# The first norm of a hybrid encoder step in another order, its sums of squares partly added in pairs on GpSimd

### What is the reference?

```python
h = rmsnorm(x, norm_mix[0])                    # x: 1056 tokens x 1024
q, k, v, r = split(h @ w_gla_in)               # 4 heads, q and k 128 wide each
z = (h @ w_a1) @ w_a2 + b_a                    # rank 16, the gate
log_a = log_sigmoid(z) / 16                    # then sums over time
```

### What was edited?

On TensorE the order is now: turns of tiles 0 to 5, sums of chunks 0 and 1, turns of tiles 6 to 8. The last tile (32 tokens) is turned into one bank and copied by one instruction. The gate rows (the table of small parameters, `prow`) are turned after the gate product of chunk 0, in bank 7; the sums of chunk 2 come after that chunk's q, k and z. For chunks 0 and 2 GpSimd adds the squares in pairs, so that four matmuls do instead of eight; chunk 1 keeps eight. ScalarE does the weight splits between the squares of chunk 0 and those of chunk 1, and the squares of chunk 2 inside the attention. GpSimd does the split of the first weights ahead of the low parts of `h`. The buffer of squares is in two halves, one of them in the place of a weight buffer that is not yet in use.

```diff
--- before.py
+++ after.py
@@ -130,7 +130,8 @@
 
         xs = at("xs", [P, 9, D], R)
         prow = at("prow", [P, 4, P], R + 9 * D)
-        sq0 = at("sq0", [P, KD, TC], R + 9 * D + 12 * P)
+        sq0a = at("sq0a", [P, KD // 2, TC], W)
+        sq0b = at("sq0b", [P, KD // 2, TC], R + 9 * D + 12 * P)
         pmix = at("pmix", [2 * KD, P], R + 9 * D + 12 * P + KD * TC)
         a1raw = at("a1raw", [P, KD * GRANK], R + 8 * T + 19 * DV + 4 * T)
         a1lo = at("a1lo", [P, KD * GRANK], R + 8 * T + 19 * DV + 4 * T, F32R)
@@ -366,6 +367,20 @@
             act.wait_ge(S("norm_ln"), NCH * n + j + 1)
             act.activation(nr[:, tc(j)], nr[:, tc(j)], ACT.Exp, scale=-0.5).then_inc(S("norm_root"), 1)
 
+        def x_squares(act, j, ks):
+
+            act.wait_ge(S("x_turned"), 6 * (j + 1))
+            for k in ks:
+                if j == 1 and k < KD - 2:
+                    act.wait_ge(S("sq0_used"), k // 2 + 1)
+                elif j == 1:
+                    act.wait_ge(S("sum_mm"), 1)
+                elif j == 2 and k < KD - 1:
+                    act.wait_ge(S("sq0_used"), 3 + k + 1)
+                elif j == 2:
+                    act.wait_ge(S("sum_mm"), 2)
+                act.activation(x_square(k), xT[:, k, tc(j)], ACT.Square).then_inc(S("sq0"), 1)
+
         def x_root_act(act, j):
 
             act.wait_ge(S("sum_mm"), j + 1)
@@ -910,21 +925,35 @@
 
         STATE_BANKS = (3, 4)
 
+        def x_sums_paired(pe, j):
+
+            for i in range(KD // 2):
+                pe.wait_ge(S("sq0_pair"), KD // 4 * j + i + 1)
+                pe.matmul(ps[:, j, 0:TC], ones[:, :], x_square(2 * i), start=(i == 0), stop=(i == KD // 2 - 1))\
+                  .then_inc(S("sum_mm" if i == KD // 2 - 1 else "sq0_used"), 1)
+
         def pe_gla(pe):
 
             pe.wait_ge(S("w_lo"), 1)
             for j in range(NCH):
                 pe_gla_t(pe, j)
                 if j == 0:
+                    pe.wait_ge(S("rows"), 17 * 16)
+                    pe.wait_ge(S("x_turned"), 16)
+                    for i in range(4):
+                        last = pe.transpose(ps[:, 7, i * P:(i + 1) * P], prow[:, i, :], ident[:, :])
+                    last.then_inc(S("par_mm"), 1)
                     pe.wait_ge(S("w_lo"), gc(0, 0)[1] + 1)
                 pe_gla_qk(pe, gc(0, 0), 0, j)
                 if j == 0:
                     pe.wait_ge(S("za_sb"), 2)
+                    pe.wait_ge(S("par_sb"), 2)
                     pe.wait_ge(S("x_turned"), 18)
                 pe_gla_z(pe, j, range(GH) if j else range(2))
                 pe_gla_qk(pe, gc(0, 0), 1, j)
                 if j == 0:
                     pe_gla_z(pe, j, range(2, GH))
+                    x_sums_paired(pe, 2)
             with pe.Fori(0, GH - 1) as h:
                 pe_gla_head(pe, h, GLA_DOWN)
                 pe.wait_ge(S("w_lo"), gc(h, 4)[1] + 1)
@@ -955,7 +984,7 @@
             def t_copy(j):
                 act.wait_ge(S("t_mm"), j + 1)
                 if j == 0:
-                    act.wait_ge(S("z_mask"), 4)
+                    act.wait_ge(S("z_mask"), 1)
                 for r_ in (0, 4):
                     last = act.activation(zs[r_ * GRANK:(r_ + 1) * GRANK, tc(j)], ps[0:GRANK, B_BANKS[j], 0:TC], ACT.Copy)
                 last.then_inc(S("t_sb"), 1)
@@ -975,15 +1004,16 @@
                 act.activation(zab[h][:, tc(j)], zab[h][:, tc(j)], ACT.Ln, bias=ones[:, 0:1]).then_inc(S("z_ln"), 1)
 
             t_copy(0)
+            x_squares(act, 2, range(KD))
             norm_out_act(act, 0, [1])
-            x_root_act(act, 2)
             act_gla_qk(act, 1, 0, 0)
             z_abs(0, 0)
             z_abs(0, 1)
-            norm_out_act(act, 0, [2])
             act_gla_qk(act, 2, 1, 0)
             z_abs(0, 2)
             z_abs(0, 3)
+            x_root_act(act, 2)
+            norm_out_act(act, 0, [2])
             t_copy(1)
             for h in range(GH):
                 z_soft(0, h)
@@ -1231,20 +1261,23 @@
             def z_scan(j, h):
                 u = GH * j + h
                 dve.wait_ge(S("z_log"), u + 1)
-                dve.wait_ge(S("z_mask"), 3)
+                dve.wait_ge(S("z_mask"), 4)
                 dve.tensor_tensor_scan(gb[:, h, scan_cols(j)], zcm[:, scan_cols(j)], gb[:, h, scan_cols(j)], 0.0,
                                        ALU.mult, ALU.add).then_inc(S("z_scan"), 1)
 
             low = slice(4 * GRANK, 5 * GRANK)
             dve.wait_ge(S("za_sb"), 1)
             dve.tensor_tensor(zah[low, :], za[low, :], zah[low, :].bitcast(F32), ALU.subtract).then_inc(S("za_sb"), 1)
+            dve.wait_ge(S("par_mm"), 2)
+            dve.tensor_copy(par[:, 0, 2 * KD:P], ps[:, 7, 2 * KD:P])
+            dve.tensor_copy(par[:, 1:4, :], ps[:, 7, P:4 * P].rearrange("p (t c) -> p t c", c=P)).then_inc(S("par_sb"), 1)
             t_low(0)
             norm_out_dve(dve, 0, 0, R_MIX, [1])
             z_min(0, 0)
             z_min(0, 1)
-            norm_out_dve(dve, 0, 0, R_MIX, [2])
             z_min(0, 2)
             z_min(0, 3)
+            norm_out_dve(dve, 0, 0, R_MIX, [2])
             t_low(1)
             for h in range(GH):
                 z_log(0, h)
@@ -1291,15 +1324,24 @@
             pool_split(pool, gc(h, 4), WC)
 
         def pool_gla(pool):
+            def x_pairs(j):
+                for i in range(KD // 2):
+                    pool.wait_ge(S("sq0"), KD * j + 2 * i + 2)
+                    pool.tensor_tensor(x_square(2 * i), x_square(2 * i), x_square(2 * i + 1), ALU.add)\
+                        .then_inc(S("sq0_pair"), 1)
+
+            x_pairs(0)
             pool_split(pool, chunk(0), KD * GRANK, A1)
+            pool_split(pool, gc(0, 0), WC)
             norm_out_pool(pool, 0, [0])
+            pool.wait_ge(S("x_mm"), 2 * (NG + 1))
+            pool.memset(zs[:, :].bitcast(F32), 0.0).then_inc(S("z_mask"), 1)
+            x_pairs(2)
             pool.wait_ge(S("par_mm"), 2)
             pool.memset(zcm[:, :], 1.0).then_inc(S("z_mask"), 1)
-            pool.wait_ge(S("z_mask"), 1)
+            pool.wait_ge(S("z_mask"), 2)
             pool.memset(zcm[:, 0:SEQ].rearrange("p (g t) -> p g t", t=GRP)[:, :, 0:1], 0.0).then_inc(S("z_mask"), 1)
             pool.memset(zcm[:, SEQ:SEQ + 1], 0.0).then_inc(S("z_mask"), 1)
-            pool.memset(zs[:, :].bitcast(F32), 0.0).then_inc(S("z_mask"), 1)
-            pool_split(pool, gc(0, 0), WC)
             norm_out_pool(pool, 0, [1, 2])
             pool_split(pool, gc(0, 1), WC)
             with pool.Fori(0, GH - 1) as h:
@@ -2273,6 +2315,14 @@
             sp_att(sp)
 
 
+        def x_square(k):
+            return (sq0a, sq0b)[k // 4][:, k % 4, :]
+
+        def x_last():
+
+            t0, n = TOK[NG]
+            return xT[:, :, t0:t0 + n], ps[:, 2, 0:KD * n].rearrange("p (k t) -> p k t", t=n)
+
         def x_tile(t, half):
 
             t0, n = TOK[t]
@@ -2397,25 +2447,16 @@
 
             log_exp_table(act)
 
-            def x_squares(j):
-                act.wait_ge(S("x_turned"), 6 * (j + 1))
-                for k in range(KD):
-                    if j and k < KD - 1:
-                        act.wait_ge(S("sq0_used"), (KD - 1) * (j - 1) + k + 1)
-                    elif j:
-                        act.wait_ge(S("sum_mm"), j)
-                    act.activation(sq0[:, k, :], xT[:, k, tc(j)], ACT.Square).then_inc(S("sq0"), 1)
-
-            x_squares(0)
-            x_squares(1)
+            x_squares(act, 0, range(KD))
+            act_split(act, chunk(0), KD * GRANK, A1)
+            act_split(act, chunk(1), WC)
+            x_squares(act, 1, range(4))
             x_root_act(act, 0)
-            act_split(act, chunk(0), KD * GRANK, A1)
+            x_squares(act, 1, range(4, KD))
             norm_out_act(act, 0, [0])
             x_root_act(act, 1)
-            act_split(act, chunk(1), WC)
             act.wait_ge(S("consts_late"), 16 * 5)
             act.activation(zah[:, :], za[:, :], ACT.Copy).then_inc(S("za_sb"), 1)
-            x_squares(2)
             act_gla(act)
             norm_act(act, 1, 1, B_FFN0)
             act.wait_ge(S("state_out"), 32 * GH + 16)
@@ -2434,19 +2475,20 @@
             dve.memset(prow[:, :, :], 0.0).then_inc(S("prow_zero"), 1)
             dve.memset(scrap[:, 1:2], 0.0).then_inc(S("state_out"), 16)
             dve.memset(epsc[:, :], EPS).then_inc(S("down_added"), 2)
-            for t in range(9):
-                for half in range(2):
-                    dve.wait_ge(S("x_mm"), 2 * t + half + 1)
-                    dve.tensor_copy(*x_tile(t, half)).then_inc(S("x_turned"), 1)
-                if t == 5:
-                    dve.wait_ge(S("par_mm"), 1)
-                    dve.tensor_copy(par[:, 0, 0:2 * KD], ps[:, 3, 0:2 * KD]).then_inc(S("par_sb"), 1)
-                    dve.wait_ge(S("par_sb"), 1)
-                    norm_out_dve(dve, 0, 0, R_MIX, [0])
-            dve.wait_ge(S("par_mm"), 2)
-            dve.tensor_copy(par[:, 0, 2 * KD:P], ps[:, 3, 2 * KD:P])
```

(56 more changed lines are left out.)

### Where does the old version spend its time?

How to read it: one execution, slowest core, us unless ns; L and a number is a source line. 1 busy time by engine, 2 the same in 40 slices (tenths; PEclk the granted TensorE clock), 3 DMA queues, 4 the chain that set the end, 5 groups by cost and what they waited for, 6 DMA issues and landing times.

```text
span 2844.8 us, 42034 instructions
## 1 busy us (share of the span) xinstructions
PE 2738.3 (96%) x17250; PEld 2623.2 (92%) x17250; DVE 1182.2 (42%) x2171; ACT 911.9 (32%) x1606; POOL 764.5 (27%) x307
## 2 busy tenths in 40 slices
PE   7899999989999999999999998999999999999999
PEld 5899999989999999999888887889899999999998
DVE  5644343454333333332722436665553333333324
ACT  5432323353111111112435666444531111111111
POOL 3111212154222222222622004222442222222220
PEclk9999999999999999999999999999999999999999
DMA  3011101111111111111113334222011111111112
GB/s 102 17 46 35 34 33 34 36 31 45 45 46 45 45 45 45 45 48 56 50 38 102 132 140 141 65 91 68 10 36 47 48 54 47 45 46 45 45 45 78
DMA packets 156522, 157.08 MB, mean 55 GB/s; under 512 B 15122, under 2 KB 137632, under 8 KB 156208
## 3 DMA queue, kind: packets, MB, share of 16 engines
q1 hardware_dynamic: 153935, 152.20, 16.9%
q10 hardware_dynamic: 2400, 2.10, 0.2%
HBM read 128.12 MB, written 26.15 MB: 54 GB/s over the span
## 4 chain that ended last, share of the span: by engine, by line
PE 86%; DVE 7%; ACT 3%; issue 2%; POOL 1%; DMA 1%; SPq 0%; DVEq 0%; POOLq 0%; ACTq 0%
PE ps L285 24%; PE ps L287 23%; PE ps L286 23%; PE ps L1775 2%; PE ps L816 2%; PE ps L1509 1%; DVE h L394 1%; PE ps L803 1%; PE ps L1759 1%; PE ps L804 1%; PE ps L805 1%; DVE xT L497 1%; DVE aP L1904 1%; DVE fa L682 1%; DVE hl L400 1%
## 5 line engine op out<-in xcount | busy, mean ns | idle before, releaser
L285 PE MATMUL ps<-hh,whi 128*128 128x352 f32 x2664 | 866.6, 325 | 16.8 <-issue 6.1
L287 PE MATMUL ps<-hh,wlo 128*128 128x352 f32 x2664 | 855.0, 321 | 0.0
L286 PE MATMUL ps<-hl,whi 128*128 128x352 f32 x2664 | 854.9, 321 | 0.0
L266 POOL TENSOR_TENSOR wlo<-wraw,whi 128x2048 fp32r<-128x2048 f32 (+1 forms) x82 | 375.7, 4582 | 681.0 <-ACT whi L259 645.4
L285 PEld LDWEIGHTS ps<-hh,whi 128*128 128x128 f32 x2664 | 500.3, 188 | 26.1 <-issue 12.4
L497 DVE TENSOR_TENSOR xT<-xT,ps 128x352 f32<-128x352 f32 x720 | 372.5, 521 | 314.3 <-PE ps L287 313.5
L286 PEld LDWEIGHTS ps<-hl,whi 128*128 128x128 f32 x2664 | 501.4, 188 | 1.1 <-issue 0.2
L287 PEld LDWEIGHTS ps<-hh,wlo 128*128 128x128 f32 x2664 | 500.1, 188 | 0.0
L285 PE MATMUL ps<-fahi,whi 128*128 128x352 f32 x1056 | 343.5, 325 | 4.2 <-DVE xT L497 1.9
L259 ACT ACTIVATE whi<-wraw 128x2048 fp32r<-128x2048 f32 x82 | 157.0, 1915 | 583.4 <-DMA wraw<-w_ffn_in 454.9
L287 PE MATMUL ps<-fahi,wlo 128*128 128x352 f32 x1056 | 341.5, 323 | 0.0
(11 more groups left out here) (290 smaller groups left out, 4137.9 us busy)
## 6 DMA issues: line engine op xcount, KB each, us to landing
wraw<-w_ffn_in SPq DMA_DIRECT2D x88, 512.0 KB, 5.0
wraw<-w_ffn_out SPq DMA_DIRECT2D x44, 512.0 KB, 4.2
wraw<-w_gla_in SPq DMA_DIRECT2D x24, 512.0 KB, 4.8
s_k<-kw SPq DMA_DIRECT2D x8, 784.0 KB, 3.3
akraw<-s_k SPq DMA_DIRECT2D x8, 784.0 KB, 4.4
s_v<-vst SPq DMA_DIRECT2D x8, 768.0 KB, 3.9
av<-s_v SPq DMA_DIRECT2D x8, 768.0 KB, 4.1
s_q<-qw SPq DMA_DIRECT2D x8, 528.0 KB, 2.9
```

The costliest lines, as they stand in the source:

```text
L266: pool.tensor_tensor(lo[:, 0:cols], raw[:, 0:cols], hi[:, 0:cols].bitcast(F32), ALU.subtract).then_inc(S("w_lo"), 1)
L285: nc.tensor.matmul(out, w[0], x[0], start=start, stop=False)
L286: nc.tensor.matmul(out, w[0], x[1], start=False, stop=False)
L287: return nc.tensor.matmul(out, w[1], x[0], start=False, stop=stop)
```

### How long did it take before?

| what | value |
| --- | --- |
| time, median of 3 runs | 2848.82 us (2847.14 to 2850.05) |
| the profiled execution's own time | 2846.8 us |
| its span | 2844.8 us |
| TensorE (PE) busy | 2738.3 us, 96% of the span |
| VectorE (DVE) busy | 1182.2 us, 42% |
| ScalarE (ACT) busy | 911.9 us, 32% |
| GpSimd (POOL) busy | 764.5 us, 27% |
| PE on the chain that ended last | 86% |
| mean granted TensorE clock | 0.99 |

### What did the forecast say?

No engine is full in the first 62 us; the order of the queues holds it. Gate projection 20.5 us sooner, less 2.5 and 0.6 given back, net 17.4, less 0.6 for shared-bank waits: 2832 us, range 2827 to 2838.

### What happened to the run time?

The edit hardly moved the run time (-0.15%).

| kernel | median | runs | lowest to highest |
| --- | --- | --- | --- |
| before | 2846.85 us | 22 | 2843.57 to 2852.64 |
| after | 2842.87 us | 22 | 2833.67 to 2847.36 |

The ratio is 0.9985, with a 95% interval of 0.9979 to 0.9991: faster, but by 4.0 us where 17 were forecast. The profiled execution of after has a span of 2838.9 us, before 2844.8.

What follows compares the result with a forecast made beforehand.

Steps and rivals of the forecast that it cites:

- The new order of the first norm: First stage, before the gate projection: sums and turns back to back on TensorE; gate starts at about 27.5 us, 20.5 sooner.
- What is given back inside the first chunk: First attention chunk: paired sums of chunk 2, 2.5 us, and row transposes, 0.6 us; chunk 1's norm ready near 43 us.
- All later work only moves up, as its loads have landed by then: Everything after the first chunk: runs earlier by the net gain, 17.4 us less 0.6, since its loads have already landed.
- The way to no gain that the prediction named: First stage: slowed GpSimd additions and split delay low parts, TensorE's clock falls, chunk 1 late; about 2846 us left.
- The rival that TensorE merely met its weights' burst sooner: TensorE's loops: being earlier, it meets its own weights' burst wherever its code lies; restoring loop heads leaves 2841 to 2844 us.

### Why the first stage gained what was forecast and the kernel did not

- **Main cause.** The change shortened the first stage by 18.0 us and the kernel by 4.0. About 14 us were lost in loops that it doesn't touch, because TensorE's code moved. It has 31 instructions fewer ahead of its loops, so the heads of the attention loop and of the second MLP loop came to lie 18 and 21 instructions ahead of the end of a block in which code is loaded, instead of 13 and 10 behind its start. After each branch back TensorE ran those few instructions and stood still until the next block came: for 3.3 and 2.2 us in the attention loop, where its clock then was at 0.50 for 6.8 and 3.4 us, and for 2.6, 1.2 and 1.0 us in the second MLP, where the clock stayed at 1.00. With 8 idle matmuls ahead of everything, which put the loop heads back, the changed kernel took 2829.32 us instead of 2842.87. With the kernel before moved to the bad places, and nothing else changed, it took 2864.86 us instead of 2847.08.

- **The new order of the first norm: right.** The prediction said that the gate product would start at 27.5 us instead of 47.95; it started at 26.62. The steps on the way fit: GpSimd's additions ended at 17.9 us (17.8 forecast), its weight split ran from 18.9 to 23.4 (18.6 to 23.2), its low parts ended at 27.3 (27), TensorE's sums and turns at 26.7 (27.3). The clock stayed at 1.00 where it had been 0.79.

- **What is given back inside the first chunk: right in size.** The paired sums of chunk 2 took 2.5 us and the row turns 0.63, as forecast (2.5 and 0.6). Chunk 1's gate product was forecast for 44 us and started at 42.5. The net gain was forecast as 17.4 less 0.6 us; the trace shows a lead of 18.0 at the end of the stage.

- **"All later work only moves up, as its loads have landed by then": this step failed.** It reasoned from data alone. The weights were indeed no problem; the code was. In the profile the attention loop took 141.5 and 137.4 us for its first two rounds, where before it took 135.3 and 133.4. That is 6.2 and 3.9 us lost, about half of it in the gaps of 3.3 and 2.2 us and the other half in the lower clock behind them. The third round gave 1.7 us back (132.5 us against 134.2; before had 3.4 us at the lower clock there, from 393.3 us). Behind the loop another 3.3 us were lost, and in the second MLP "issue" took 3.6 us more than before. So a lead of 17.6 us at the loop's first round was 5.9 us at the end of the traced execution.

- **The way to no gain that the prediction named: did not happen.** It feared slow GpSimd additions and a falling clock in the first stage, for a time of 2846 us. GpSimd's additions for chunk 0 took 0.91 us each, as forecast, and the clock stayed at 1.00 there; the added low clock came at 219 us and for another reason.

- **The rival that TensorE merely met its weights' burst sooner: excluded as the cause.** With the loop heads back the burst of weights filled 0.83 of the DMA engines in the same 4 us, and TensorE went on without a gap; with the kernel before moved to the bad places the gaps came though TensorE was no earlier. The burst does go with the length of the gaps. At each return its first packet came 4.0 to 4.4 us after the branch. Where the next block of code had been asked for about by then (4.0 to 4.2 us after the branch), the gap at a bad place was 2.0 and 2.2 us in the attention loop and 1.0 to 1.4 in the second MLP; where it was asked for later (5.1 to 6.5 us), 3.2 to 3.4 and 2.5 to 3.1. Whether the burst is what delays that request was not tried.

- **The forecast of 2832 us** is 2.7 us above what the change gave once the code lay as before (2829.32, which even pays 1.7 us of lead for the 8 extra matmuls), and 10.9 below what it gave as written. Of the 2.7, 1.7 come from the start: the forecast took its 17 us off 2848.82 us, and beside those runs the kernel before took 2847.08.

### What carries over to other kernels?

Where an engine runs a loop whose body is long, adding or removing a few instructions anywhere ahead of it moves the loop's head among the blocks in which code is loaded, and that alone was worth 13.6 and 17.8 us here, about as much as the change itself. Look for idle time by "issue" just behind a branch back in the traces of both kernels before a change's worth is judged, and put the loop heads of both at the same places, so that they are compared alike. Here heads 10 to 13 instructions behind a block's start and in its middle (133 and 164) had no such gap, and heads 18 to 22 ahead of its end had one at every return. A lead followed from milestone to milestone shows where it is lost; here that was never in the lines of the diff.

### What did the runs show of the hardware?

- After a branch back TensorE's own queue of issued matmuls covers most of the first code transfer: the branch at 211.98 us, the code of the head running from 215.6, and only 1.02 us of idle time. The second transfer is asked for only when the head already runs: 2.0 us later in this case (217.64), 0.6 to 2.9 us over all returns at bad places, and its code runs 2.2 to 3.3 us after that (here 2.6, at 220.27). A head 18 instructions ahead of a boundary pays for that, one 243 ahead of it does not: only the first, short gap stands there (1.18 us at this return before the change).
- The code of a loop is loaded anew at each return, though the body of the attention loop is 1859 instructions: the changed kernel asked for ten blocks of 16 KB between its first two returns.
- The first MLP loop, with its head at 133 or at 164 of 256, shows no second gap in either kernel.
- In the attention loop of the changed kernel a gap of 3.3 us on TensorE was followed by 6.8 us at the lower clock (0.50) and one of 2.2 us by 3.4 us, so that the clock took about as much again as the gap. It is not always so: gaps of 2.6, 1.2 and 1.0 us in the second MLP of the same trace were followed by none, while with only the attention loop's head put back gaps of 3.0 and 2.5 us there were followed by 3.4 us each.
- The gaps are not the same at equal places of the code: behind the attention loop's first two returns they were 3.3 and 2.2 us after the change, and 2.0 and 3.4 us with only the second MLP loop's head moved. The times spread over 13.7 us in 22 runs of the changed kernel and over 4.0 us in 5 runs with the loop heads back; that the gaps make this spread is not shown.
